# Hyena's first projection block, moved into the end of DeltaNet's preparation

## The chip, the cores and the metric

One core of a Trainium2 chip runs the whole program. The metric is device time in microseconds (us), the median of the runs; a profile of one execution stands beside it. Engines: PE (TensorE, with PEld for its weight loads), DVE (VectorE), ACT (ScalarE), POOL (GpSimd) and SP, which here only issues DMAs.

## The reference

One layer of a model with four token mixers. The input, normalised and modulated, is projected by `w_in`; its columns go to gated linear attention (GLA), Hyena, Mamba and DeltaNet. The mixers' outputs are concatenated and projected by `w_out`, and an expert layer follows. What matters here, for 1,024 latent tokens and 256 context tokens:

```
u_l = modulate(x, ...) @ w_in          # 768 of its columns are Hyena's
uc  = short_conv(u, conv_w, conv_b)    # three taps along the tokens
v, x1, x2 = jnp.split(uc, [256, 512])  # six blocks of 128 columns
h = hyena_filters(...)                 # a small MLP with three sines
z = x1 * long_conv(v, h...)            # then x2 * long_conv(z, ...)
# DeltaNet, per chunk of 128 tokens: a triangular solve, then a scan
sol = triangular_solve(m + I, rhs); step: s = s * decay + k_end^T v_new
```

## The kernel before, in words

The program is a row of stages. In a stage each engine has its own list of instructions, written out by hand and tied by semaphores; at a stage's end every engine drains, counts up one common semaphore and waits until all five have (lines 195 to 197). So a stage begins when its slowest engine is through. Three stages matter.

**dn_a, DeltaNet's preparation** (line 1882). There are 20 units n (10 chunks by 2 directions). For each unit PE makes k·k and q·k products, ACT the decay, DVE multiplies them into a tile `dn_ma` (lines 2074, 2082, 2086), and SP stores the tile to DRAM (`store(n)`, line 1903). Between, PE computes DeltaNet's output gate (`gate_product`), whose weights lie in blocks 4 and 5 of `yT`. POOL inverts the 32x32 diagonal blocks of the first eight units by substitution (lines 1874 and 1876), does 20 of 31 steps, and hands the rest to DVE. SP then stores the inverse (line 1836) and SP and ACT load it back as `dn_diag` (line 1845). After its last product PE runs 24 dummy matmuls on a constant table (`keep_busy`, line 233), each of them two records in the trace.

**dn_s, the scan** (line 2107): ten steps `st`. A step starts with `p5` (line 2184) on the loaded `dn_diag` and `dn_mT`. POOL meanwhile inverts the two later groups of units, of which the first is needed from step 4 on: SP waits for it, stores it (1836), loads `dn_diag` (1845), then `dn_mT` (1851), in this order.

**hy_c, Hyena's projection** (`project_conv`, line 516): six blocks of 128 columns, each in two chunks of 512 tokens. Every float32 product is three matmuls of rounded parts (high·high, high·low, low·high, lines 621 to 623), so a chunk is 24 matmuls of 128x128 by 512 and a block 48. ACT makes a block's high weights (599), DVE the low ones (608). ACT moves a chunk from PSUM to a line (757), starts the convolution (769), DVE adds two taps (814, 818), ACT finishes (`finish`, 727), PE turns the block to tokens (`to_tokens`, 583), DVE copies it (787).

Two other jobs run in the lists of hy_c. The norm of DeltaNet's output: DVE 871 to 885, then PE turns it (`norm.pe`, 893) into PSUM banks 3, 4, 6, 7, and ACT copies it out of them (`norm.act_out`, 860). PE waits for these copies before it uses one of the banks again (`norm.free`). And Hyena's filters (`FilterLayers`): `side.pe` (2694) waits for 21 small DMAs that SP issues one after another from the start of the stage (2673 to 2680), DVE takes the argument of the sine (2738 to 2748), ACT the sine (2725).

The order of ACT for block i: high weights of block i + 1, evacuation of the first chunk, `finish(i - 1)`, the sine `side.act(i - 1)`, evacuation of the second chunk, and in a set block `norm.act_out`. PE's order:

```
for i: both chunks of block i
       if i == ahead - 1: norm.pe          # ahead is 1
       to_tokens(i - 1);  side.pe(i)
```

Of the kernel before, what the change touches and what calls it, by code (L numbers as in the profile page):

```python
# [515 lines left out]
def project_conv(nc, S, A, name, blocks, plan, norm, side, ctx=True, weights=None, later=False, part=None, ring=None, w=None, w_low=None,  # L516
                 act_at=None):
# [14 lines left out]
    lo = [LAT_AT if x else CTX_AT for x in lat]  # L532
    with Stage(nc, name, "zeroed prod evac centre conv_ch conv_done tok_t tok_e cm_done w_hi w_lo "
# [54 lines left out]

        def w_high(i, k):

            return S.w_low[:, k, HY_COLS + P * (i % 2):HY_COLS + P * (i % 2) + P]

        def split_high(act, i):
            for j in QUARTERS if i == 0 else (None,):
                if i == 0:
                    act.wait_ge(weights[j], 16)
                ks = slice(0, KD) if j is None else slice(2 * j, 2 * j + 2)
                col = blocks[i]["col"]
                nc.scalar.activation(w_high(i, ks), S.w[:, ks, col:col + P], ACT.Copy).then_inc(s.w_hi, 1)

        def split_low(dve, i, quarters=range(4)):
            for x, j in enumerate(QUARTERS if i == 0 else (None,)):
                if x not in quarters:
                    continue
                dve.wait_ge(s.w_hi, x + 1 if i == 0 else i + 4)
                ks = slice(0, KD) if j is None else slice(2 * j, 2 * j + 2)
                col = blocks[i]["col"]
                nc.vector.tensor_tensor(S.w_low[:, ks, col:col + P], S.w[:, ks, col:col + P], w_high(i, ks).bitcast(F32),
                                        ALU.subtract).then_inc(s.w_lo, 1)

        def rounded(pe, i, c, out):
            out = out.rearrange("p (a b) -> p a b", a=2)
            t0 = chunks[c][0]
            a0 = (t0 - CTX) // CTX
            col = blocks[i]["col"]
            for x, k in enumerate([2 * j + e for j in QUARTERS for e in range(2)]):
                if c == mine[i][0] and (i == 0 and k % 2 == 0 or x == 0):
                    pe.wait_ge(s.w_lo, x // 2 + 1 if i == 0 else i + 4)
# [45 lines left out]
        def _(pe):  # L664
# [5 lines left out]
            def bank_free(i, c):  # L670
                if i >= 2 and base[i - 2] + sum(x <= c for x in mine[i - 2]):
                    pe.wait_ge(s.evac, base[i - 2] + sum(x <= c for x in mine[i - 2]))
                if i >= 1:
                    norm.free(s, pe, 3 * (i % 2) + c)

            for i, b in enumerate(blocks):
                for c in mine[i]:
# [4 lines left out]
                    if weights:  # L682
                        last = rounded(pe, i, c, S.ps[:, 3 * (i % 2) + c, :])
                    for k in range(0 if weights else KD):
                        last = nc.tensor.matmul(S.ps[:, 3 * (i % 2) + c, 0:n], (S.w if w is None else w)[:, k, b["col"]:b["col"] + P],
                                                S.hT[:, k, t0:t0 + n], start=(k == 0), stop=(k == KD - 1))
                    last.then_inc(s.prod, 1)
                if part:
# [18 lines left out]
        def _(act):  # L707
            if weights:
                split_high(act, 0)
# [19 lines left out]
            for i, b in enumerate(blocks):  # L729
                if weights and i + 1 < NB:  # L730
# [7 lines left out]
                for x, c in enumerate(mine[i]):  # L738
# [6 lines left out]
                    src = S.ps[:, 3 * (i % 2) + c, 0:n]  # L745
# [31 lines left out]
        def _(dve):  # L777
# [12 lines left out]
            if weights:  # L790
                split_low(dve, 0, range(3))
                norm.dve(s, dve, ch, lambda: split_low(dve, 0, range(3, 4)))
# [7 lines left out]
            for i, b in enumerate(blocks):  # L800
                if weights and i + 1 < NB:
                    split_low(dve, i + 1)
# [943 lines left out]
def deltanet(nc, S, A, norm):  # L1746
# [135 lines left out]
    with Stage(nc, "dn_a", "r_in*5 e0 e kb kb_v kbt kbc kbc_a em em_v kk qk mt at og og_out zeroed cleared taken sub d_st moved chain pchain") as s:  # L1882
# [3 lines left out]
        MA = [plan.take(f"dn_ma{i}", [P, 2, HEADS, P]) for i in range(DN_RING)]  # L1886

# [6 lines left out]
        def _(sp):  # L1894
# [43 lines left out]
        def _(pe):  # L1938
# [50 lines left out]
            keep_busy(nc, S, 6, 24)  # L1989

        @s.block.scalar
        def _(act):
            for n in range(N):
# [17 lines left out]
                if 2 <= n < N - 3:  # L2011
# [5 lines left out]
                    load(nc.scalar, n + 3)  # L2017
            act.wait_ge(s.zeroed, 1)
# [35 lines left out]
        def _(dve):  # L2054
# [39 lines left out]
            for n in range(HEAD, N):  # L2094
# [3 lines left out]
                if n == HEAD + LT - OG_AHEAD:  # L2098
# [3 lines left out]
                    last.then_inc(s.zeroed, 1)  # L2102
            dve.wait_ge(s.sub, 1)
# [547 lines left out]
class FilterLayers(Side):  # L2651
# [59 lines left out]
    def end_pe(self, s, pe):  # L2711
# [3 lines left out]
        for q in range(2):  # L2715
            self.nc.tensor.matmul(self.ps[0:1, q, 0:DG], self.h[self.rows(q), 0:1], self.w4[self.rows(q), 0:DG],
# [34 lines left out]
def hyena(nc, S, A, norm):  # L2751
# [5 lines left out]
    for b in range(6):  # L2757
# [12 lines left out]
                              weights=S.hy_w, later=True)  # L2770
# [32 lines left out]
    with Stage(nc, "hy_f", "tables turn_in d_in centre conv_1 conv_2 x2 taps tapped first skipped mixed even odd copied turned added_even "  # L2803
# [72 lines left out]
        def _(dve):  # L2876
            dve.wait_ge(win_in, 16)
            for n, lt in enumerate(ORDER_T):
# [7 lines left out]
                if n == 0:  # L2886
# [3 lines left out]
                    nc.vector.tensor_tensor(taps[0:1, 0, 1, :, :], S.ps[0:1, 0:2, 0:DG],  # L2890
# [1085 lines left out]
```

## Time and profile before

| | us |
|---|---|
| median of 3 runs | 1727.04 |
| lowest and highest | 1724.84, 1727.08 |
| the profiled execution | 1726.73 |
| its span, first to last instruction | 1724.9 |

PE is busy for 1541.6 us of the span (89%), DVE for 1214.7, ACT for 919.8 and POOL for 304.6. These are averages over stages with different limits; the stages of the change lie between 530 and 845 us. The times in the rows below are us from the start of the span; a row of the timeline gives start, length, engine, line and operation, the number of records (x), and in brackets the idle time before it with what ended it.

### The profile page before, as it was taken

To read this page: it belongs to the slowest core of one execution; us is meant where nothing else is said; L and a number is where in the kernel's file an instruction comes from. 1 tells how busy PE (TensorE), PEld (TensorE's weight loads), DVE (VectorE), ACT (ScalarE), POOL (GpSimd) and SP (SyncE) were. 2 spreads that over 40 slices of the span, in tenths; PEclk is the share of its full clock that TensorE was granted. 3 is DMA by queue.
4 is the path that set the end of the run, shared out by engine and by line. 5 is a ranking of instruction groups with operands and counts; after the bars stand their busy time and mean duration, and the time that the engine had idled before them with its cause. 6 is when DMAs were issued, how large, how long until landed. Compare 5 with 4: busy or idle time off the path is not lost. (4 is left out here: it accounts for less than half of the span.)

```text
span 1724.9 us, 21667 instructions
## 1 busy us (share of the span) xinstructions
PE 1541.6 (89%) x8270; PEld 1249.9 (72%) x8270; DVE 1214.7 (70%) x1409; ACT 919.8 (53%) x1310; POOL 304.6 (18%) x371
## 2 busy tenths in 40 slices
PE   6899999998997799999899896299999999999991
PEld 3686788787876678877377685178888888888871
DVE  4872754396656656666699655798888888888873
ACT  5441354375447376643110453177777777777753
POOL 0300410070005686000000361000100010001001
PEclk9999999998999899999999997599999999999996
DMA  9571310041018633410321443399999999999957
GB/s 346 167 267 44 133 50 1 3 153 59 7 32 241 212 94 104 129 36 1 122 98 50 161 146 120 137 368 391 375 395 397 399 384 390 397 394 387 383 212 219
DMA packets 109098, 345.13 MB, mean 200 GB/s; under 512 B 37501, under 2 KB 46998, under 8 KB 84419
## 3 DMA queue, kind: packets, MB, share of 16 engines
q1 hardware_dynamic: 99534, 320.34, 49.2%
q0 software_dynamic: 5328, 18.88, 4.6%
q10 hardware_dynamic: 4133, 4.53, 1.0%
q8 instruction: 66, 1.08, 0.3%
q14 instruction: 37, 0.30, 0.1%
HBM read 301.14 MB, written 37.32 MB: 196 GB/s over the span
## 5 line engine op out<-in xcount | busy, mean ns | idle before, releaser
L3721 DVE TENSOR_TENSOR w_lo<-w_raw,w_hi 128x2048 fp32r<-128x2048 f32 x192 | 438.1, 2291 | 64.0 <-ACT w_hi L3663 64.0
L3663 ACT ACTIVATE w_hi<-w_raw 128x2048 fp32r<-128x2048 f32 x192 | 368.1, 1918 | 145.4 <-PE ps L3608 132.9
L3606 PE MATMUL ps<-w_hi,xsT_hi 128*128 128x512 f32 x512 | 202.1, 395 | 1.1 <-DVE xsT_lo L3726 1.1
L3608 PE MATMUL ps<-w_hi,xsT_lo 128*128 128x512 f32 x512 | 199.8, 390 | 0.0
L3607 PE MATMUL ps<-w_lo,xsT_hi 128*128 128x512 f32 x512 | 199.5, 390 | 0.0
L3574 POOL DMA_INDIRECT moe_sum<-y,idx_col x15 | 30.3, 2020 | 461.2 <-ACT y L3683 430.2
L3606 PEld LDWEIGHTS ps<-w_hi,xsT_hi 128*128 128x128 f32 x512 | 96.3, 188 | 20.8 <-DVE xsT_lo L3726 1.5
L3608 PEld LDWEIGHTS ps<-w_hi,xsT_lo 128*128 128x128 f32 x512 | 96.1, 188 | 20.2
L3607 PEld LDWEIGHTS ps<-w_lo,xsT_hi 128*128 128x128 f32 x512 | 96.2, 188 | 19.2
L3606 PE MATMUL ps<-w_hi,hiddenT_hi 128*128 128x512 f32 x256 | 99.7, 390 | 0.6 <-DVE hiddenT_lo L3738 0.6
L3607 PE MATMUL ps<-w_lo,hiddenT_hi 128*128 128x512 f32 x256 | 99.6, 389 | 0.0
L3608 PE MATMUL ps<-w_hi,hiddenT_lo 128*128 128x512 f32 x256 | 99.6, 389 | 0.0
L3606 PEld LDWEIGHTS ps<-w_hi,hiddenT_hi 128*128 128x128 f32 x256 | 48.1, 188 | 11.0 <-DVE hiddenT_lo L3738 1.0
L3608 PEld LDWEIGHTS ps<-w_hi,hiddenT_lo 128*128 128x128 f32 x256 | 48.1, 188 | 10.0
L3607 PEld LDWEIGHTS ps<-w_lo,hiddenT_hi 128*128 128x128 f32 x256 | 48.1, 188 | 9.9
L655 PE MATMUL ps<-hT_lo,mb_w_hi 128*128 128x512 f32 x128 | 50.5, 395 | 0.0
L1876 POOL TENSOR_TENSOR dn_block_inv<-dn_block_inv,dn_block_tmp 128x247 f32<-128x247 f32 (+15 forms) x82 | 46.9, 572 | 6.4
L757 ACT ACTIVATE mb_c_line<-ps 128x512 f32<-128x512 f32 (+1 forms) x20 | 18.3, 917 | 52.8 <-PE ps L660 49.9
L3224 POOL TENSOR_TENSOR yT_lo<-yT,yT_hi_half 128x512 fp32r<-128x512 f32 x4 | 5.3, 1332 | 231.5 <-ACT yT_hi_half L3353 231.5
L1874 POOL TENSOR_TENSOR dn_block_tmp<-dn_block_l,dn_block_inv 128x247 f32<-128x247 f32 (+15 forms) x82 | 44.2, 539 | 6.4
L233 PE MATMUL ps<-tables 128*128 128x256 f32 x138 | 38.3, 439 | 6.0 <-DVEq L196 2.7
L1213 DVE SCALAR_TENSOR_TENSOR mod_acc<-w_mod_row,silu_cond,mod_acc 128x1024 f32<-128x1024 f32 x28 | 37.6, 1343 | 7.4 <-DMA w_mod_row<-in_w_mod 5.6
(619 smaller groups left out, 3643.0 us busy)
## 6 DMA issues: line engine op xcount, KB each, us to landing
w_raw<-in_moe_w_gate SPq DMA_DIRECT2D x64, 1024.0 KB, 6.8
w_raw<-in_moe_w_up SPq DMA_DIRECT2D x64, 1024.0 KB, 8.7
w_raw<-in_moe_w_down SPq DMA_DIRECT2D x64, 1024.0 KB, 9.1
w_mod_row<-in_w_mod SPq DMA_DIRECT2D x32, 512.0 KB, 4.9
w_mod<-in_w_mod SPq DMA_DIRECT2D x8, 1024.0 KB, 17.6
dn_ma<-dn_ma SPq DMA_DIRECT2D x16, 512.0 KB, 3.7
dn_mT<-dn_ma SPq DMA_DIRECT2D x20, 256.0 KB, 3.4
x_tile<-in_x SPq DMA_DIRECT2D x8, 512.0 KB, 15.7
```

The costliest lines, as they stand in the source:

```text
L233: nc.tensor.matmul(S.ps[:, bank, 0:256], S.t("ident"), S.tab[:, 0:256], start=True, stop=True)
L655: nc.tensor.matmul(pairs(c), ring[:, i % 2, k, :], S.h_low[:, k, t0:t0 + 512].rearrange("p (a b) -> p a b", a=2), start=False, stop=False)
L757: nc.scalar.activation(d, src, ACT.Copy).then_inc(s.evac, 1)
L1213: nc.vector.scalar_tensor_tensor(acc[:, i, :], wm[q % 4][:, :], S.silu_c[:, k, 0:1], acc[:, i, :], ALU.mult, ALU.add).then_inc(s.added, 1)
L1874: ch(ops.tensor_tensor(t, bl[:, j + 1:DB, j:j + 1].to_broadcast([P, i, c]), bd[:, j:j + 1, 0:c].to_broadcast([P, i, c]), ALU.mult))
L1876: last = ops.tensor_tensor(bd[:, j + 1:DB, 0:c], bd[:, j + 1:DB, 0:c], t, ALU.subtract)
L3574: pool.indirect_dma_start(A["moe_sum"], bass.IndirectOffsetOnAxis(ap=S.icol[:, u:u + 1], axis=0), y[:, :], None, compute_op=ALU.add).then_ ...
L3606: nc.tensor.matmul(out, h[:, kk, :], wh[w][:, c:c + 512], start=kk == 0, stop=False)
L3607: nc.tensor.matmul(out, h[:, kk, :], wl[w][:, c:c + 512], start=False, stop=False)
L3608: last = nc.tensor.matmul(out, l[:, kk, :], wh[w][:, c:c + 512], start=False, stop=kk == KD - 1)
L3663: nc.scalar.activation(wh[q % RING][:, :], S.raw[q % RAW][:, :], ACT.Copy).then_inc(s.hi, 1)
L3721: nc.vector.tensor_tensor(wl[q % RING][:, :], S.raw[q % RAW][:, :], wh[q % RING][:, :].bitcast(F32), ALU.subtract).then_inc(s.lo, 1)
```

## The change

Block 0 of Hyena's projection is computed in dn_a. Its weights (128 columns, 512 KB in pieces of 512 bytes) are loaded by SP behind `store(16)` into block 4 of `yT`; ACT makes the high part, DVE the low part in place, after its products and before its share of the substitution. PE does the 48 matmuls of 512 columns after its last product, into PSUM banks 6 and 7, and then 16 dummy matmuls in place of 24. ACT copies both banks to `hy_first_line` in SBUF, which nothing overwrites in the scan.

In hy_c block 0 becomes two dummy matmuls that only count the semaphore `prod`; ACT takes its chunks from `hy_first_line`. PE starts with block 1. `norm.pe` moves from behind block 0 to behind block 1 (`ahead` is 2), `side.pe(0)` from behind block 0 to between the two chunks of block 1, and the banks of the blocks are exchanged. The first tap of the filter goes to banks 2 and 3.

```
 project_conv(..., first=None):
+    start = 0 if first is None else 1
+        def bank(i, c): return 3 * ((i + start) % 2) + c
         # split_high, split_low, rounded: quarters for block `start`, not 0
-        ahead = 2 if part and lat[0] and lat[1] else 1
+        ahead = 2 if first is not None or part and lat[0] and lat[1] else 1
   PE:
             for i, b in enumerate(blocks):
+                if i < start:
+                    for c in mine[i]:
+                        nc.tensor.matmul(S.ps[:, 7, 0:256], S.t("ident"), S.tab[:, 0:256], start=True, stop=True
+                                         ).then_inc(s.prod, 1)
+                    continue
                 for c in mine[i]:
...
                     last.then_inc(s.prod, 1)
+                    if i == start == 1 and c == mine[i][0]:
+                        side.pe(s, pe, 0)
   ACT:
-                    src = S.ps[:, 3 * (i % 2) + c, 0:n]
+                    src = S.ps[:, bank(i, c), 0:n] if i >= start else first[:, t0 - CTX:t0 - CTX + n]
   ACT and DVE:
-                if weights and i + 1 < NB:
+                if weights and start < i + 1 < NB:
                     # split_high(i + 1), split_low(i + 1)
 deltanet, stage dn_a
+        hw, hw_low, hw_high = at_block(4, ...), at_block(4, ...), at_block(5, ...)
+        S.hy_first = nc.alloc_sbuf_tensor_at("hy_first_line", [P, SEQ], F32, offset=SBUF_END - 384 - SEQ * 4)
   SP:
                 store(n)
+                if n == N - 4:
+                    sp.wait_ge(s.og, LT - OG_AHEAD)
+                    sp.dma_start(hw[:, :, :], A["w_in"][0, :, HY0:HY0 + P].rearrange("(p k) n -> p k n", p=P)).then_inc(s.hy_in, 16)
   PE:
             pe.wait_ge(s.kbc_a, N - HEAD)
-            keep_busy(nc, S, 6, 24)
+            pe.wait_ge(s.og_out, LT - OG_AHEAD)
+            pe.wait_ge(s.hy_hi, 1)
+            for c in range(2):
+                for k in range(KD):
+                    nc.tensor.matmul(pair(c), hw_high[:, k, :], high(k, c), start=(k == 0), stop=False)
+                    nc.tensor.matmul(pair(c), hw_high[:, k, :], low(k, c), start=False, stop=False)
+            pe.wait_ge(s.hy_lo, 1)
+            for c in range(2):
+                for k in range(KD):
+                    last = nc.tensor.matmul(pair(c), hw_low[:, k, :], high(k, c), start=False, stop=(k == KD - 1))
+            last.then_inc(s.hy_prod, 1)
+            pe.wait_ge(s.mt, N - 1)
+            keep_busy(nc, S, 0, 16)
   ACT, behind its last unit and ahead of its load of dn_diag:
+            act.wait_ge(s.hy_in, 16)
+            nc.scalar.activation(hw_high[:, :, :], hw[:, :, :], ACT.Copy).then_inc(s.hy_hi, 1)
+            act.wait_ge(s.hy_prod, 1)
+            act.wait_ge(ma_st[(N - 1) % DN_RING], stored((N - 1) % DN_RING, N))
+            nc.scalar.activation(S.hy_first[:, :], S.ps[:, 6:8, :].rearrange("p a b -> p (a b)"), ACT.Copy).then_inc(s.hy_out, 1)
   DVE, behind its last product:
+            dve.wait_ge(s.hy_hi, 1)
+            nc.vector.tensor_tensor(hw_low[:, :, :], hw[:, :, :], hw_high[:, :, :].bitcast(F32), ALU.subtract).then_inc(s.hy_lo, 1)
             dve.wait_ge(s.sub, 1)
 FilterLayers.end_pe and hy_f: banks 2 + q in place of q
```

## Rows read from the trace of the kernel before

**Rows 1.** Timeline of PE, end of dn_a and start of dn_s.
```profile
576.08 12.23 PE L233 MATMUL ps<-tables 128*128 128x256 f32 x48
...
596.22 2.04 PE L2184 MATMUL ps<-dn_diag,dn_mT 128*128 128x128 f32 x8 [7.91 <-DMA dn_diag<-dn_d]
```

**Rows 2.** Timeline of DVE, end of dn_a.
```profile
575.87 0.68 DVE L2082 TENSOR_TENSOR dn_ma<-dn_rel,tables 128x512 f32<-128x512 f32 x1
...
582.21 0.40 DVE L1874 TENSOR_TENSOR dn_block_tmp<-dn_block_l,dn_block_inv 128x231 f32<-128x231 f32 x1 [4.94 <-POOL dn_block_inv L1876]
```

**Rows 3.** Timeline of POOL, end of dn_a.
```profile
576.02 1.03 POOL L1874 TENSOR_TENSOR dn_block_tmp<-dn_block_l,dn_block_inv 128x255 f32<-128x255 f32 x1
...
577.89 0.63 POOL L1874 TENSOR_TENSOR dn_block_tmp<-dn_block_l,dn_block_inv 128x252 f32<-128x252 f32 x1
```

**Rows 4.** Timeline of SP, end of dn_a: the store of unit 16, and the loads of dn_diag.
```profile
569.14 0.34 SPq L1903 DMA_DIRECT2D dn_ma<-dn_ma  x1
...
592.41 5.88 SPq L1845 DMA_DIRECT2D dn_diag<-dn_d  x12
```

**Rows 5.** Line 196, the drain that ends a stage, end of dn_a: durations in ns, then start.
```profile
L196 ACTq DRAIN  x1: 161/161/161, 594.4 to 594.4; - x1
```

**Rows 6.** DMA issues by line (KB each, median us to landing), around 566 and around 750.
```profile
dn_ma<-dn_ma SPq DMA_DIRECT2D x2, 512.0 KB, 3.4
...
hy_window<-in_window SPq DMA_DIRECT2D x1, 1024.0 KB, 5.5
```

**Rows 7.** Stretches of 1 us: length, busy by engine, then granted clock, DMA share, GB/s.
```profile
576.00:577.00 1.00, 1.00 (x6) 0.83 (x3) 0.96 (x2) 0.00 (x0) 0.98 (x1) 0.50 0.77 315
...
579.00:580.00 1.00, 1.00 (x6) 0.83 (x5) 0.00 (x0) 0.00 (x0) 0.90 (x2) 0.81 0.94 359
...
593.00:594.00 1.00, 0.00 (x0) 0.00 (x0) 0.00 (x0) 0.00 (x0) 0.00 (x0) 0.51 0.31 48
...
739.00:740.00 1.00, 1.00 (x4) 0.77 (x4) 0.97 (x3) 0.00 (x0) 0.00 (x0) 0.60 0.10 14
```

**Rows 8.** Timeline of PE in dn_s, step 3 to 4.
```profile
645.92 1.16 PE L2184 MATMUL ps<-dn_diag,dn_mT 128*128 128x128 f32 x8 [0.29 <-DMA dn_mT<-dn_ma]
```

**Rows 9.** Timeline of PE in hy_c, from its start to block 2.
```profile
735.56 2.90 PE L233 MATMUL ps<-tables 128*128 128x256 f32 x6 [1.76 <-PEq L209]
737.90 0.99 PE L621 MATMUL ps<-hT_hi_spare,w_mixer_lo 128*128 128x512 f32 x1
...
749.73 0.39 PE L623 MATMUL ps<-hT_hi_y,w_mixer_lo 128*128 128x512 f32 x1
749.96 1.91 PE L893 MATMUL ps<-tables,dn_o 128*128 128x128 f32 x16
751.80 1.98 PE L2694 MATMUL ps<-hy_feats,hy_fw 33*128 33x512 f32 x4
...
765.65 0.48 PE L621 MATMUL ps<-hT_hi_spare,w_mixer_lo 128*128 128x512 f32 x1
```

**Rows 10.** Timeline of SP in hy_c: the last of the small loads.
```profile
748.39 0.60 SPq L2680 DMA_DIRECT2D hy_fw<-in_hy_w  x1
```

**Rows 11.** A stretch of 0.25 us, columns as in rows 7.
```profile
750.50:750.75 0.25, 0.25 (x5) 0.25 (x4) 0.00 (x0) 0.25 (x2) 0.00 (x0) 1.00 0.02 0
```

**Rows 12.** Timeline of DVE in hy_c.
```profile
745.05 2.29 DVE L885 TENSOR_TENSOR dn_o<-dn_o,dn_og 128x2048 f32<-128x2048 f32 x1
747.26 1.22 DVE L608 TENSOR_TENSOR w_mixer_lo<-w_mixer,w_mixer_lo 128x1024 fp32r<-128x1024 f32 x1
...
756.75 0.75 DVE L2738 TENSOR_TENSOR hy_fw_both<-hy_fw 128x256 f32<-128x256 f32 x2
```

**Rows 13.** Timeline of ACT in hy_c.
```profile
750.65 2.42 ACT L860 ACTIVATE yT<-ps,norm_cols 128x512 f32<-128x512 f32 x4
...
763.82 1.06 ACT L2725 ACTIVATE hy_h<-hy_arg 128x1024 f32<-128x1024 f32 x1 [1.48 <-DVE hy_arg L2748]
764.98 0.60 ACT L757 ACTIVATE hy_c_line<-ps 128x512 f32<-128x512 f32 x1
```

More of the change, by code:

```diff
@@ L587, in project_conv, with bank @@
         QUARTERS = (0, 1, 2, 3)
+        def bank(i, c):
+            return 3 * ((i + start) % 2) + c
         def w_high(i, k):
@@ L593, in split_high @@
         def split_high(act, i):
-            for j in QUARTERS if i == 0 else (None,):
-                if i == 0:
+            for j in QUARTERS if i == start else (None,):
+                if i == start:
                     act.wait_ge(weights[j], 16)
@@ L616, in rounded @@
             for x, k in enumerate([2 * j + e for j in QUARTERS for e in range(2)]):
-                if c == mine[i][0] and (i == 0 and k % 2 == 0 or x == 0):
-                    pe.wait_ge(s.w_lo, x // 2 + 1 if i == 0 else i + 4)
+                if c == mine[i][0] and (i == start and k % 2 == 0 or x == 0):
+                    pe.wait_ge(s.w_lo, x // 2 + 1 if i == start else i - start + 4)
                 high = S.h_high[k][:, a0:a0 + 2, :]
@@ L673, in bank_free @@
                 if i >= 1:
-                    norm.free(s, pe, 3 * (i % 2) + c)
+                    norm.free(s, pe, bank(i, c))
             for i, b in enumerate(blocks):
+                if i < start:
[3 more added lines that the diff above has]
+                    continue
                 for c in mine[i]:
@@ L708, in _ @@
             if weights:
-                split_high(act, 0)
+                split_high(act, start)
             if part:
@@ L790, in _ @@
             if weights:
-                split_low(dve, 0, range(3))
-                norm.dve(s, dve, ch, lambda: split_low(dve, 0, range(3, 4)))
+                split_low(dve, start, range(3))
+                norm.dve(s, dve, ch, lambda: split_low(dve, start, range(3, 4)))
             elif part and lat[0]:
@@ L800, in _ @@
             for i, b in enumerate(blocks):
-                if weights and i + 1 < NB:
+                if weights and start < i + 1 < NB:
                     split_low(dve, i + 1)
@@ L1881, in deltanet @@
     plan = Plan(nc, mark)
-    with Stage(nc, "dn_a", "r_in*5 e0 e kb kb_v kbt kbc kbc_a em em_v kk qk mt at og og_out zeroed cleared taken sub d_st moved chain pchain") as s:
+    with Stage(nc, "dn_a", "r_in*5 e0 e kb kb_v kbt kbc kbc_a em em_v kk qk mt at og og_out zeroed cleared taken sub d_st moved chain pchain "
+                            "hy_in hy_hi hy_lo hy_prod hy_out") as s:
         R = [plan.take(f"dn_rel{i}", [P, HEADS, P]) for i in range(5)]
@@ L2715, in end_pe @@
         for q in range(2):
-            self.nc.tensor.matmul(self.ps[0:1, q, 0:DG], self.h[self.rows(q), 0:1], self.w4[self.rows(q), 0:DG],
+            self.nc.tensor.matmul(self.ps[0:1, 2 + q, 0:DG], self.h[self.rows(q), 0:1], self.w4[self.rows(q), 0:DG],
                                   start=True, stop=True)
@@ L2769, in hyena @@
     line, conv = project_conv(nc, S, A, "hy_c", blocks, Plan(nc, SBUF_END - 384 - CONV_BYTES), norm, side, ctx=False,
-                              weights=S.hy_w, later=True)
+                              weights=S.hy_w, later=True, first=S.hy_first)
     assert side.end <= SBUF_END - 384 - CONV_BYTES
```

17 lines of the change are left out of this document (11 added, 6 removed).

## The prediction

> **What bounds the kernel now.** I read the timelines of the five engines around the two places that the change touches, then the granted clock there, then the waits of the scan between them.
>
> End of dn_a. PE is the engine with time to spare: its last product is out at 576.1, dummy matmuls follow until 588.3, and its next real one starts at 596.22, released by the load of `dn_diag` [rows 1]. What ends last is another chain: POOL's substitution, DVE's share of it from 582.21 (DVE sat idle 4.94 us before it) [rows 2], the store and the load of the inverse [rows 4], and with the load's issue on ACT the stage, at 594.4 + 0.16 = 594.6 [rows 5]. PE's dummies end 6 us ahead of that.
>
> The scan dn_s is PE and its partners in turn, but at step 4 PE waits 0.29 us for `dn_mT` [rows 8]. By the order of SP's list that load stands behind the inverse that POOL makes from the start of the stage. So POOL's chain, from the stage's start to step 4, has no slack: a later start of dn_s arrives at step 4 whole.
>
> hy_c. From 737.90 on PE goes from block to block [rows 9], so a block taken away looks like a block won. But two other chains run beside block 0. SP issues the small loads of the filters one by one; the last is out at 748.39 + 0.60 = 748.99 [rows 10] and its data moves until about 750.5 [rows 11]; `side.pe` starts at 751.80 without an idle [rows 9], so today block 0 hides the loads. And DVE is busy with the norm until 745.05 + 2.29 = 747.34 [rows 12].
>
> **The change part by part.**
>
> *PE in dn_a.* Matmuls of 512 columns follow each other at 749.96 - 749.73 = 0.23 at the full clock [rows 9]. The clock is not full here: it is at half (0.50) in 576 to 577 and rises at 579.4, since the slice from 579 has 0.81 [rows 7]; ahead of it PE had only scattered products. Dummy records take (737.90 - 735.56)/6 = 0.39 at half [rows 9]; of the 48 before, 8.5 went by until 579.4 and 39.5 in the 8.9 us after, 0.226 each [rows 1]. The ratio is 1.73, so a matmul of 512 columns takes 0.40 at half. The 48 new ones: 8.3 until 579.4, the other 39.7 x 0.23 = 9.1, end at 588.5. Then 16 dummies are 32 records x 0.226 = 7.2: PE is through at 595.7, its drain (0.16 as ACT's, [rows 5]) at 595.9. That is later than 594.6: **PE's dummy tail now ends the stage, +1.3**.
>
> *When the weights come.* SP issues them behind `store(16)`, at 569.14 + 0.34 = 569.5 [rows 4]. A transfer of their size lands in 3.4, one with as many pieces (1,024) and twice the bytes in 5.5 [rows 6]; a queue behind `store(16)` (until 572.5) may add up to 3.0. So 572.9 to 578.0; ACT's pass over 128x1024 adds 1.06 [rows 13]; PE could start between its own 576.1 and 579.1. I take 575.0 + 1.06 = 576.1, no wait, by the row with the same pieces. High end: +3.0 more. The stores behind are waited for by nothing that ends last in this stage.
>
> *DVE and POOL.* The low part is one pass of 1.22 [rows 12], inside DVE's 4.94 of idle. But POOL substitutes at that time, and a step of it that overlaps a DVE pass of 0.68 over two SBUF tiles [rows 2] took 1.03 where its like takes 0.63 [rows 3]: 0.40 per 0.68, so 0.7 for 1.22, on the chain that ended the stage. That chain then ends at 595.3, still ahead of PE's 595.9. It is the low end of this part: +0.7 if PE were early.
>
> The Trainium skill, page "SBUF — State Buffer", section "Who interferes with whom", says that a DVE instruction with two SBUF inputs and a GpSimd instruction that reads SBUF exclude each other and the later one blocks fully. By that rule the low end would be up to 1.2 in place of 0.7; the sum stays, PE ending later either way. The 0.40 in [rows 3] is less than a full pass, as a step that meets the second half of one would show.
>
> ACT's copy of both banks (about 1.06, from 588.7) is done before its load of `dn_diag`, which comes after 592.4 [rows 4]: nothing, unless the weights are 3 late.
>
> *dn_s.* PE comes warm into its first step: 8 records took 2.04 [rows 1] against 1.16 at the full clock [rows 8]. This gain ends at step 4, where POOL's later start counts: +1.3 stays.
>
> *hy_c*, in times of the old trace. Two dummies for block 0 are 4 records at 0.39: block 1 starts at 737.90 + 1.6 = 739.5. The clock rises at 739.8 (0.60 in that slice, [rows 7]); 24 matmuls, one of them slow: first chunk out at 745.2. Now comes `side.pe(0)`, and its loads are there only at 750.5 to 751.8. I take 750.7. **PE stands still for 5.5 us.** After PE's stop at 588.3 [rows 1] the granted clock was at half in the slice from 593 [rows 7], 4.7 later, so I take half here: the four records, 1.98 before [rows 9], take 3.4, done at 754.1.
>
> From there one chain, each link in the order of its engine: DVE's argument, 756.75 to 763.82, 7.07 [rows 12, 13], until 761.3 with 0.1 for the signal; ACT's sine, 1.16 until its next instruction, 762.4; the second chunk of block 1, which stands behind the sine in ACT's list, 0.60, 763.0; the four copies of `norm.act_out`, 2.42, 765.4 [rows 13]. `to_tokens(0)` needs the banks that the third and fourth copy free. PE itself is long through (block 1 at 759.9, `norm.pe` 1.91 more, 761.8 [rows 9]). After the last copy four transposes, 1.91/4 = 0.48: block 2 starts at 765.9. Before, it started at 765.65 [rows 9]. **So of the 11 us of block 0 nothing is left: +0.3.** Bounds: loads at 750.5 and a full clock give -1.3; 751.8 and half give +1.4. From block 2 on the order is the old one.
>
> The other edits (banks, first tap, evacuation from SBUF, the window's load behind `norm.pe`) cost nothing: 128x512 passes on ACT while it would wait for PE, and a load of 5.5 [rows 6] that hy_f needs only after 818.
>
> *Sum.* 1.3 + 0.3 = +1.6. The profiled execution took 1726.73, so 1728.3; the median of the runs is 0.31 above it, 1728.6. I forecast 1728.5: no change that can be told, which for this kernel means within 0.2%, 3.45 us (1723.6 to 1730.5).
>
> **The rivals.**
>
> *B, the clock stays up in the new wait.* Against: the slice from 593. For: 4.7 there and 5.5 here are not far apart, and one fall is all that the rows show. Then 1.4 less: 1727.1.
>
> *C, the weights come late; it ends slower.* In dn_a, each us after 576.1 at which ACT's high part is ready moves PE's tail, the stage and by POOL's chain everything. It decides from 1.9 late on (landing at 576.9 or later), where 1730.5 is passed; at the bound, 3.0, it is 1731.6. For: the queues are busy then, with `store(16)` just ahead. Against: equal bytes land in 3.4.
>
> *E, a second fall of the clock.* PE idles about 3.0 us ahead of `to_tokens(0)` (761.8 to 764.8). A clock at half for 4.2 us, as at the start of hy_c (735.56 to 739.8), would cost 4.2 x (1 - 1/1.73) = 1.8: 1730.3.
>
> *D, the block is won.* If neither loads nor sine bound, PE would go on: 745.2 + 2.0 + 5.5 + 1.9 + 0.9 = 755.5 for block 2, -10.1, in all -8.8: 1718. With the loads alone in time, the chain would start from DVE's norm at 747.3 and save at most 6.6, in all -5.3. Against: SP's list is not touched, and its last issue stands at 748.99 [rows 10]. Only a misread order leaves room for it.
>
> **How the numbers follow.** A, as worked out, 0.53; its own range is 1726 to 1731. B 0.15, C 0.12, E 0.12, D 0.08. The range leaves out most of D and the end of C and takes in the spread of the runs: 1724.6 to 1732.3. Slower by over 0.2%: C, half of E, and 0.04 of A, 0.22. Faster: D without its mildest forms, 0.07. The same: 0.71.
>
> **What would show it.** In dn_a, PE's dummy records end last, past 595, and the drain of PE, not of ACT, releases the other engines; POOL's steps around 577 to 579 are longer. In dn_s, PE's wait for `dn_mT` at step 4 has grown by about a microsecond. In hy_c, an idle of 5 to 6 us stands in the middle of block 1, ended by the last small load; the granted clock after it is half; block 2 starts 30 us after the stage did, as before. Wrong would be: no idle between the chunks of block 1 (then D), a stage end of dn_a at 594.6 or before, or a block 2 that starts more than 2 us earlier or later after its stage's start than 765.65 - 735.56 = 30.1.

## The result, and the profile after

| | median of the runs (lowest to highest) | ratio to before, 95% interval | profiled execution: time, span, granted clock |
|---|---|---|---|
| before | 1726.79 (1724.84 to 1730.82), 15 runs | | 1726.73, 1724.9, 0.948 |
| changed | 1733.26 (1729.11 to 1735.39), 15 runs | 1.0029 [1.0021, 1.0037] | 1734.59, 1732.8, 0.943 |

The change made the kernel slower, by 1727.04 x 0.0029 = 5.0 us (3.6 to 6.4); the means of the runs lie 5.1 apart, the medians 6.5. I had forecast no change that can be told, which meant within 0.2%; the loss is beyond that. On 1727.04 it makes 1732.0, at the very end of the stated range (1732.3) and a little past the end of case C (1731.6); the median itself, 1733.26, lies above the range. The profiled execution lies 1.33 above its median, so the stages below add up to more than 5.0.

To see where, I cut both traces at four places that the engines pass in any version: the start of POOL's widest substitution step (128x256, in dn_a), POOL's first memset of dn_s, its first memset of hy_c, and SP's load of `hy_dft` that opens the stage after. Stage starts are 574.16, 594.65, 735.52, 818.51 before and 573.33, 598.26, 742.16, 825.52 after. So dn_a from that step on grew from 20.49 to 24.93 (+4.44), the scan from 140.87 to 143.90 (+3.03), hy_c from 82.99 to 83.36 (+0.37). What lies ahead of the first mark is 0.83 shorter, what lies behind the last 0.89 longer; nothing was changed in either, and both differ by more than this between the traces of the other runs below. The sum, 7.90, is the difference of the spans.

**End of dn_a.** The timeline of the changed kernel (start, duration, engine, line, operation; in brackets the idle before it and what ended it):

```profile
568.69 0.55 SPq L1942 DMA_DIRECT2D hy_w_first<-in_w_in  x1
576.74 1.06 ACT L2053 ACTIVATE hy_w_first_hi<-hy_w_first 128x1024 fp32r<-128x1024 f32 x1 [5.74 <-DMA hy_w_first<-in_w_in]
577.77 0.68 POOL L1888 TENSOR_TENSOR dn_block_inv<-dn_block_inv,dn_block_tmp 128x252 f32<-128x252 f32 x1
577.83 1.70 DVE L2143 TENSOR_TENSOR hy_w_first_lo<-hy_w_first,hy_w_first_hi 128x1024 fp32r<-128x1024 f32 x1 [1.39 <-ACT hy_w_first_hi L2053]
577.94 0.77 PE L2015 MATMUL ps<-hT_hi_spare,hy_w_first_hi 128*128 128x512 f32 x1 [2.65 <-ACT hy_w_first_hi L2053]
578.53 1.48 POOL L1886 TENSOR_TENSOR dn_block_tmp<-dn_block_l,dn_block_inv 128x247 f32<-128x247 f32 x1
591.11 7.07 PE L233 MATMUL ps<-tables 128*128 128x256 f32 x32
592.80 1.82 ACTq L1857 DMA_DIRECT2D dn_diag<-dn_d  x4
598.26 0.95 POOL L1873 MEMSET dn_block_inv<- 128x1024 f32 x1 [16.04 <-PEq L196]
598.41 1.13 PE L2225 MATMUL ps<-dn_diag,dn_mT 128*128 128x128 f32 x8 [0.23 <-PEq L196]
601.11 1.13 PE L2225 MATMUL ps<-dn_diagT,dn_mT 128*128 128x128 f32 x8 [1.57 <-DVE dn_diagT L2420]
```

The DMA issues of 566 to 580 (KB each, median us to landing):

```profile
dn_ma<-dn_ma SPq DMA_DIRECT2D x5, 512.0 KB, 4.2
hy_w_first<-in_w_in SPq DMA_DIRECT2D x1, 512.0 KB, 8.0
```

The store of `dn_ma` that SP issues 1.9 behind the weights (570.56), and the same store before (571.40):

```profile
dn_ma<-dn_ma SPq DMA_DIRECT2D x1, 512.0 KB, 7.2
dn_ma<-dn_ma SPq DMA_DIRECT2D x1, 512.0 KB, 3.3
```

The clock where PE begins (columns as in [rows 7]):

```profile
578.00:580.00 2.00, 2.00 (x5) 1.61 (x6) 1.53 (x1) 0.00 (x0) 1.92 (x2) 0.50 0.98 349
580.00:582.00 2.00, 2.00 (x6) 1.52 (x6) 0.00 (x0) 0.00 (x0) 1.76 (x4) 0.50 0.99 289
```

This is one chain. The weights land 8.0 us after the issue; ACT's pass takes 1.06; PE, idle 2.65, starts at 577.94, 578.77 in times of before, where 576.1 was forecast [rows 1]. Until 582 its clock is granted at half (0.50, 1.2 GHz). Its dummies end at 598.18, and POOL, like the other engines, is released by PE's drain (`PEq L196`), where ACT's ended the stage before [rows 5]. ACT had issued its last load of `dn_diag` at 594.62. POOL's step beside DVE's low pass took 1.48 where its like took 0.63 [rows 3].

**The scan.** PE at the first products of steps 3 (635.07) and 4 (650.81), changed kernel:

```profile
632.70 0.43 PE L2269 MATMUL ps<-dn_z,dn_invT 64*64 64x128 f32 x2 [0.48 <-ACT dn_z L2392]
633.32 1.82 PE L2269 MATMUL ps<-dn_z,dn_invT 64*64 64x128 f32 x14 [0.19 <-ACT dn_z L2392]
635.07 2.03 PE L2225 MATMUL ps<-dn_diag,dn_mT 128*128 128x128 f32 x8
650.81 2.07 PE L2225 MATMUL ps<-dn_diag,dn_mT 128*128 128x128 f32 x8 [1.46 <-DMA dn_mT<-dn_ma]
652.67 1.69 PE L2225 MATMUL ps<-dn_diagT,dn_mT 128*128 128x128 f32 x8
```

And before, ahead of step 3:

```profile
631.05 1.08 PE L2228 MATMUL ps<-dn_z,dn_invT 64*64 64x128 f32 x14 [0.19 <-ACT dn_z L2351]
```

Before, the scan began at half (2.04, [rows 1]) and came to step 4 with an idle of 0.29 and the full clock (1.16, [rows 8]). Now it begins at the full clock (1.13 at 598.41). The clock falls for the first time ahead of step 3 (1.82 at 633.32 where the trace before has 1.08, then 2.03), behind idles of 0.48 and 0.19 that stood there before too. At step 4 PE idles 1.46 and comes out at half once more (2.07).

**hy_c**, changed kernel:

```profile
742.16 0.10 POOL L558 MEMSET hy_c_line<- 128x1 f32 x1 [58.38 <-POOLq L209]
746.19 0.58 PE L626 MATMUL ps<-hT_hi_spare,w_mixer_lo 128*128 128x512 f32 x1
754.15 0.60 SPq L2721 DMA_DIRECT2D hy_fw<-in_hy_w  x1
756.89 3.78 PE L2735 MATMUL ps<-hy_feats,hy_fw 33*128 33x512 f32 x4 [4.87 <-DMA hy_fw<-in_hy_w]
760.59 0.79 PE L626 MATMUL ps<-hT_hi_spare,w_mixer_lo 128*128 128x512 f32 x1
767.77 1.06 ACT L2766 ACTIVATE hy_h<-hy_arg 128x1024 f32<-128x1024 f32 x1 [8.89 <-DVE hy_arg L2789]
768.99 1.91 PE L905 MATMUL ps<-tables,dn_o 128*128 128x128 f32 x16
769.19 0.60 ACT L769 ACTIVATE hy_c_line<-ps 128x512 f32<-128x512 f32 x1 [0.36 <-PE ps L628]
769.68 2.42 ACT L872 ACTIVATE yT<-ps,norm_cols 128x512 f32<-128x512 f32 x4
771.66 1.23 PE L584 MATMUL ps<-tables,hy_c_act 128*128 128x128 f32 x8 [0.77 <-ACT yT L872]
772.65 0.48 PE L626 MATMUL ps<-hT_hi_spare,w_mixer_lo 128*128 128x512 f32 x1
```

The clock at the fall and at the next rise:

```profile
756.00:757.00 1.00, 0.11 (x1) 0.11 (x1) 0.49 (x1) 0.47 (x1) 0.00 (x0) 0.69 0.11 41
757.00:758.00 1.00, 1.00 (x2) 0.48 (x3) 0.00 (x0) 0.98 (x2) 0.00 (x0) 0.50 0.00 0
766.00:767.00 1.00, 1.00 (x5) 0.80 (x4) 1.00 (x1) 0.00 (x0) 0.00 (x0) 0.69 0.00 0
```

Block 1 starts 4 us into the stage; after its first chunk PE idles 4.87 until the last small load is there; the filter's matmul runs at half (3.78), and so does most of block 1's second chunk, to about 766.6. The sine starts at 767.77 and is through at 768.83; ACT then idles 0.36 for that chunk, which PE ends only then. The four copies of `norm.act_out` behind it end at 772.1, and block 2 starts at 772.65, 30.49 after the stage, where it was 30.13 [rows 9].

### The profile page after: what moved, and what is told of

Its sections match the earlier page's. It is cut to its first block and busy times, and to the rows that moved or that the text cites. A ratio compares the mean times of both kernels' runs of the same rounds, so it can differ in the third digit from the quotient of the medians.

```text
span 1732.8 us, 21648 instructions
## 1 busy us (share of the span) xinstructions
PE 1544.4 (89%) x8258; PEld 1250.9 (72%) x8258; DVE 1210.2 (70%) x1409; ACT 920.8 (53%) x1311; POOL 306.1 (18%) x371
## 3 DMA queue, kind: packets, MB, share of 16 engines
q8 instruction: 66, 1.08, 0.3%
## 5 line engine op out<-in xcount | busy, mean ns | idle before, releaser
L3648 PEld LDWEIGHTS ps<-w_lo,hiddenT_hi 128*128 128x128 f32 x256 | 48.2, 188 | 10.1
L3607 POOL DMA_INDIRECT xs<-h,idx_col x16 | 24.2, 1510 | 95.4 <-DVE idx_col L3803 59.4
```

Of the source, the lines that this page charges most:

```text
L3607: pool.indirect_dma_start(xs[:, :], None, A["h2"], bass.IndirectOffsetOnAxis(ap=S.icol[:, e:e + 1], axis=0)).then_inc(S.xs_in, 16)
L3648: nc.tensor.matmul(out, h[:, kk, :], wl[w][:, c:c + 512], start=False, stop=False)
```

## The experiments

The theory: PE is late at the end of dn_a because the weights land late, and its tail then ends the stage; PE's full clock at the start of the scan makes it wait at step 4, where the clock falls; in hy_c the order of three queues around the filter's sine holds block 2. The rivals: the chain POOL, SP, ACT itself is later; the scan's own tiles land later; PE's idle, or DVE's work, costs the block.

All experiments in one table. The stages are cut at the four marks above; "product" is the duration of PE's 8 matmuls at the start of the scan and at step 4, "idle" that before the latter. Each row's trace is one execution; the ratio is over all runs. e8 ran once.

| | ratio to before | dn_a | first product | idle at step 4 | product there | scan | hy_c |
|---|---|---|---|---|---|---|---|
| before | | 20.49 | 2.04 | 0.29 | 1.16 | 140.87 | 82.99 |
| changed | 1.0029 [1.0021, 1.0037] | 24.93 | 1.13 | 1.46 | 2.07 | 143.90 | 83.36 |
| e1 no tail | 1.001 [1.0, 1.002] | 21.54 | 2.05 | 0.99 | 1.16 | 140.97 | 83.72 |
| e2 early weights | 1.0004 [0.9991, 1.0018] | 20.80 | 2.05 | 0.61 | 1.16 | 141.59 | 81.98 |
| e3 split loads | 1.0018 [1.0009, 1.0028] | 23.48 | 1.13 | 2.14 | 2.08 | 142.94 | 79.87 |
| e4 order | 0.9973 [0.9962, 0.9984] | 25.09 | 1.13 | 2.66 | 2.07 | 143.27 | 73.47 |
| e5 early + order | 0.9951 [0.9938, 0.9964] | 20.79 | 2.04 | 1.27 | 1.75 | 142.37 | 74.24 |
| e6 dn_a only | 1.0036 [1.0022, 1.005] | 24.86 | 1.13 | 2.21 | 1.82 | 143.30 | 82.59 |
| e7 busy at step 4 | 1.0019 [1.0009, 1.003] | 24.30 | 1.13 | none | 1.13 | 141.40 | 82.96 |
| e8 whole rows | | 26.20 | 1.13 | 2.88 | 1.60 | 144.04 | 82.67 |
| e9 no low part | 1.0015 [1.0006, 1.0025] | 20.69 | 1.13 | 2.80 | 2.06 | 144.20 | 83.84 |
| e10 e5, no tail | 0.9948 [0.9934, 0.9961] | 20.54 | 2.04 | 0.77 | 1.16 | 141.07 | 74.31 |
| e12 before, warm | 1.0011 [1.0, 1.0021] | 20.49 | 1.85 | none | 1.16 | 141.80 | 82.47 |
| e13 PE's order only | 1.0035 [1.0022, 1.0047] | 23.36 | 1.13 | 0.28 | 1.16 | 140.77 | 84.58 |

### Which link ends dn_a

**e1, without the tail.**

```diff
             pe.wait_ge(s.mt, N - 1)
-            keep_busy(nc, S, 0, 16)
```

> The changed kernel without the 16 dummy matmuls that PE runs behind the block's products at the end of the preparation. Theory (PE's late tail ends the stage): the stage then ends with the chain DVE, SP, ACT, some 3.4 us earlier than in the changed kernel (594.8 instead of 598.2 on its trace), and the whole is about 1730 us, 1.0018 of before. Rival (that chain itself was pushed out by the added load and passes): the stage ends where it did and the whole stays at 1733. Second rival (the dummies keep TensorE's clock): the granted clock falls at the start of the scan and the 3.4 us are lost again there.

```profile
580.67 1.50 POOL L1886 TENSOR_TENSOR dn_block_tmp<-dn_block_l,dn_block_inv 128x252 f32<-128x252 f32 x1
598.48 0.95 POOL L1873 MEMSET dn_block_inv<- 128x1024 f32 x1 [12.64 <-ACTq L196]
```

ACT's drain ends the stage again, 3.4 earlier: 21.54 instead of 24.93. The 1.05 that stay over before are, to 0.87, POOL's step beside DVE's pass (1.50 against 0.63). The clock at the start of the scan fell as the second rival said (2.05), and it cost nothing: the scan is 140.97. That pointed to the scan.

**e2, weights early**, in another area, six steps sooner; the memset of that area had to move behind DVE's low pass.

```diff
-                if n == N - 4:
-                    sp.wait_ge(s.og, LT - OG_AHEAD)
+                if n == HEAD:
                     sp.dma_start(hw[:, :, :], ...
```

> The changed kernel with the block's 512 KB of weights loaded some six steps earlier, by SP, into another part of SBUF, so that they lie there when PE comes to them; the memset of that part moves behind DVE's low pass. Theory (the landing of 8.0 us made PE wait 2.65 us and put it on the half clock): the weights are there, PE starts its products about 2.6 us earlier, at the full clock if the wait was what let it fall (2 us more), and the stage ends 2.6 to 3.4 us earlier than in the changed kernel: about 1729.8 us, 1.002 of before. Rival (the products start when the chain's last factors are split, and PE's wait only changes its name): no change, 1733. Second rival (an early load pushes out the loads of the chain's own tiles): the loop before it gets longer by up to 3 us.

```profile
573.26 0.50 PE L2015 MATMUL ps<-hT_hi_spare,hy_w_first_hi 128*128 128x512 f32 x1
595.19 0.95 POOL L1873 MEMSET dn_block_inv<- 128x1024 f32 x1 [12.34 <-ACTq L196]
```

PE starts without an idle and at the full clock, and the stage ends by ACT's drain, 0.31 later than before. Not all of PE's earlier start is the load: with the memset (2.11 us of DVE's time) out of the way, PE's last products of the loop ended 3.1 earlier too, counted from POOL's widest step. Late weights are the cause in the changed kernel's trace, but not the only way to its time: in e3, e4, e6, e8 and e13 the loop of PE, ACT and DVE itself ended 1.5 to 2.3 later behind POOL's widest step, PE idled only 0 to 1.3 for the weights, and the stage still took 23.4 to 26.2. In e4 and e6 the lag, seen in DVE's passes, stands 10 us ahead of that step already, before the weights' load is issued; its cause was not found.

**e8, whole rows**: the load reads 4 KB pieces from other rows of `w_in` instead of 512-byte pieces, so block 0 is computed with wrong weights.

> The changed kernel, but the 512 KB for the block are read from 128 rows of w_in in pieces of 4 KB instead of 512 bytes: other numbers, so the Hyena block is computed with wrong weights and only the time counts. Theory (the small pieces make the load slow): it lands in 4 to 5 us, as the other 512 KB loads around it do, instead of 8.0 (6.5 to 6.9 in three other runs), PE starts its products about 2 us earlier without a wait, and PE's tail ends the stage 2 to 3 us sooner. Rival (the other transfers in flight at that moment make it slow): it still takes 6.5 to 8 us.

```profile
hy_w_first<-in_w_in SPq DMA_DIRECT2D x1, 512.0 KB, 7.0
```

It still took 7.0. The same load took 8.0 in the changed kernel and 6.1 to 7.3 in the seven other runs that issue it there; six steps earlier, in e2, e5 and e10, it took 5.5 to 6.5. So the size of the pieces isn't the cause. The store behind the load overlaps with it and is long as well: 5.1 to 7.3 in the nine traces with the load in this place, 3.3 before and 4.9 in e12, which has the old code there. The traffic around it is what is left as the cause; no run took it away. The Trainium skill, page "DMA: Bandwidth & Descriptors", section "Specifications", gives 512 bytes as the smallest piece for full rate; that 4 KB pieces landed no sooner agrees.

**e9, without the low part** of the weights: DVE's pass and 16 of the 48 matmuls left out, the block computed less exactly.

> The changed kernel without the third of the block's three products: DVE's pass over the weights' low part and the 16 matmuls behind it are left out, so that the block is computed less exactly. Theory (two prices: the pass takes 0.87 us from POOL's chain while both run, and 16 matmuls of 0.23 us are in PE's tail): POOL's step beside the pass takes 0.6 us again, PE's tail ends 3.6 us earlier, and the preparation ends with its own chain as before, 20.5 to 20.8 us behind POOL's widest step instead of 24.9; the scan as without the tail or as with it, depending on whether PE is still busy at its start. About 1729 us or 1727. Rival (POOL's delay comes from the DMA traffic): POOL's step still takes 1.5 us, and the stage ends at 21.5 us.

```profile
575.50 0.62 POOL L1886 TENSOR_TENSOR dn_block_tmp<-dn_block_l,dn_block_inv 128x247 f32<-128x247 f32 x1
```

```profile
591.94 1.13 PE L2219 MATMUL ps<-dn_diag,dn_mT 128*128 128x128 f32 x8 [1.55 <-DMA dn_diag<-dn_d]
...
643.41 2.06 PE L2219 MATMUL ps<-dn_diag,dn_mT 128*128 128x128 f32 x8 [2.80 <-DMA dn_mT<-dn_ma]
```

POOL's step is 0.62 again, so its delay is DVE's pass and not the transfer, and dn_a ends 0.20 from before. And the scan, behind a stage that ends in time, is 3.3 longer than before: the stage's lateness is not what lengthens it. PE's dummies ended 0.6 ahead of the scan here, it started at the full clock (1.13), idled 2.80 at step 4 and came out at half (2.06).

**e6, dn_a's part alone**: the block is also computed in hy_c, as before (`first=` not passed), and the copy stays unused.

> Only the preparation's part of the change: the block's products, passes, load and copy are all made there, but Hyena's projection computes all its blocks itself, as before, so the copy is unused. Theory (the loss arises in the preparation and, through the scan behind it, in the scan; Hyena's projection gives back nothing and costs nothing): preparation +4.4 us against before, scan +2 to +3, projection 83.0 as before; about 1732.5 to 1733.5 us, as the changed kernel. Rival (the loss is in Hyena's projection, the stall of 4.87 us at the small loads): 1727 to 1728 us here.

1.0036: the whole loss, with hy_c at 82.6. It arises in dn_a and dn_s.

### What the scan lost

**e7, PE kept busy at step 4.**

```diff
             def p5(st, d):
                 n, t, b, i = unit(st, d)
+                if (st, d) == (4, 0):
+                    pe.wait_ge(s.zc, n - 1)
+                    keep_busy(nc, S, b, 6)
                 pe.wait_ge(mt_in[i], 16 * (st // 2 + 1))
```

> The changed kernel with 6 dummy matmuls of 256 columns in front of the scan's step 4, where PE waited 1.5 to 2.7 us for dn_mT and came out of the wait at the half clock. Theory (PE, at the full clock from the stage's first instant, runs ahead of POOL's chain, waits there, and the clock's fall in that wait costs the scan some 1.5 us): step 4 starts at the same place, 51.5 to 52.5 us after the scan's start, its first products take 1.16 us instead of 2.07, and the scan is 1.3 to 1.7 us shorter: 141.5 instead of 143; the whole about 1731.5 us. Rival (the scan is longer because the tiles of step 4 land later, whatever the clock): step 4's products are faster, but the scan stays at 143 us.

```profile
644.65 2.86 PE L233 MATMUL ps<-tables 128*128 128x256 f32 x12
647.35 1.13 PE L2228 MATMUL ps<-dn_diag,dn_mT 128*128 128x128 f32 x8
```

Step 4 starts at 647.35 - 595.10 = 52.25 into the scan, nearly as late as in the changed kernel (52.55), but at the full clock, and the scan is 141.40. The table says the same from the other side. From step 4 to the end of the scan take 89.2 to 89.7 in the seven traces whose product there has the full clock, and 90.9 to 91.8 in the seven where it doesn't: the fall costs some 1.9 in the mean. In the changed kernel it is 1.75 of the 3.03; the other 1.28 is step 4 itself coming later, 52.55 instead of 51.27. PE isn't what came later: start less idle, it was ready for step 4 at 51.09, before at 50.98. The load of `dn_mT` was. SP issued it 47.95 into the scan, 47.73 before, and the two loads landed in 4.2 instead of 3.6.

So the theory fits the changed kernel's own trace only in part: the first fall, ahead of step 3, had eaten the gain of the warm start, and PE did not come early to step 4. In e3, e4, e6, e8 and e9, which begin warm and keep the clock until then, it does: PE is ready at 49.6, waits 2.1 to 2.9, and the clock falls in that wait. In these five and e7 SP's eight small loads ahead of `dn_mT` took 4.4 to 5.1 us to issue, in the other eight traces 3.6 to 4.3; so a PE that is ahead and a later `dn_mT` go together. Why, is open.

**e12, the kernel before with a warm start**: 12 more dummy matmuls at the end of its dn_a.

> The kernel before, with 12 more dummy matmuls (24 records, 5.4 us) at the end of its preparation, so that PE ends some 0.5 us ahead of the stage instead of 6 and comes to the scan at the full clock; nothing else of the change. Theory (a warm start of the scan is no gain, since step 4 waits for POOL's chain anyway, and a loss, since PE waits there long enough to fall to the half clock): preparation 20.5 as before, the scan's first products 1.13 us instead of 2.04, at step 4 a wait over 1.4 us and products of about 2 us, scan 142.5 to 144 instead of 140.9; about 1728.7 us, 1.0015. Rival (the changed kernel's longer scan comes from its late stage, its added transfers or its tiles): the scan is 140.9 or, by the warm start, about 1 us shorter; 1725.5 to 1726.5.

```profile
597.44 1.85 PE L2184 MATMUL ps<-dn_diag,dn_mT 128*128 128x128 f32 x8 [2.56 <-DMA dn_diag<-dn_d]
```

Inconclusive: PE idled 2.56 after the dummies and began at half after all (1.85), so what was to be tested did not happen. The clock fell once more at the end of step 0 (step 1's product took 2.00), again behind idles of 0.48 and less, and PE came to step 4 without an idle. e9 is the run that shows the wait and the fall behind a stage that ends in time.

### What holds block 2 in hy_c

**e3, split loads**: 6 of the 21 small loads issued by ACT, behind its first high passes.

> The changed kernel with 6 of the 21 small loads of the filter network issued by ACT instead of SP at the start of Hyena's projection, so that SP's last one leaves some 3.5 us sooner. Theory (PE stands still 4.87 us inside the projection for the small loads, and the filter's first sine behind it holds block 2): the stall falls to about 1 us, block 2 starts 3.5 to 4 us earlier within the stage, and the time is 1729.5 us (1.0016 of before). Rival (block 2 waits for the weights, split and normalisation in DVE, or for ACT's convolution of block 1, whatever the filter does): the stall shrinks and block 2 stays, 1733. The issues cost ACT about 6 times 0.6 us at the start of the stage, which its high passes wait behind: up to 3.6 us later if that is on the path.

```profile
750.20 1.98 PE L2736 MATMUL ps<-hy_feats,hy_fw 33*128 33x512 f32 x4 [1.53 <-DMA hy_fw<-in_hy_w]
763.76 1.95 PE L584 MATMUL ps<-tables,hy_c_act 128*128 128x128 f32 x8 [2.54 <-ACT yT L873]
```

PE's idle falls from 4.87 to 1.53, block 2 starts 26.35 into the stage, 4.1 sooner, and hy_c is 3.5 shorter: the loads are the head of the chain. PE still idles 2.54 for `norm.act_out` at its end.

**e13, PE's order alone**: the filter's matmul behind block 1's second chunk.

```diff
-                    if i == start == 1 and c == mine[i][0]:
+                    if i == start == 1 and c == mine[i][-1]:
                         side.pe(s, pe, 0)
```

> Of the new order in Hyena's projection only PE's part: the filter's first matmul behind block 1's second chunk instead of its first, DVE and ACT as in the changed kernel. Theory (the sine's place in ACT's queue ahead of block 1's second chunk and of the copies to tokens holds block 2, through the chain small loads, filter's matmul, DVE's 7 us of argument, sine): PE's stall of 4.87 us goes, the filter's matmul ends about 1 us earlier than with the stall, and block 2 starts 29.0 to 30.0 us into the stage instead of 30.5; the time 1731 to 1732. Rival (PE's stall itself is what the block is lost to): block 2 at 25.6, 1727.

```profile
755.63 1.97 PE L905 MATMUL ps<-tables,dn_o 128*128 128x128 f32 x16
766.22 1.96 PE L584 MATMUL ps<-tables,hy_c_act 128*128 128x128 f32 x8 [8.63 <-ACT yT L872]
767.83 0.77 PE L626 MATMUL ps<-hT_hi_spare,w_mixer_lo 128*128 128x512 f32 x1
```

```profile
762.80 1.06 ACT L2766 ACTIVATE hy_h<-hy_arg 128x1024 f32<-128x1024 f32 x1 [8.57 <-DVE hy_arg L2789]
```

PE's idle is gone from block 1 and stands, 8.63 long, ahead of block 2, which starts 30.33 into the stage as with the stall. A little later than my 29 to 30, and far from the rival's 25.6: PE's stall was not what the block was lost to. The copies of `norm.act_out` did end 0.8 sooner within the stage; PE gave most of that back, for behind an idle of 8.63 it came out at half (1.96 for the transposes instead of 1.23), and hy_c is 84.58.

This run also begins its scan warm behind a late stage and loses nothing in it (140.77):

```profile
599.57 1.54 PE L2225 MATMUL ps<-dn_diagT,dn_mT 128*128 128x128 f32 x8 [1.57 <-DVE dn_diagT L2420]
```

The clock fell already here, in step 0; PE was ready for step 4 at 51.09, idled 0.28 and kept the full clock.

**e4, the whole order**: e13, and DVE splits block 2's weights ahead of block 1's convolution, and ACT runs the sine behind the first copies.

```diff
+                        if i > 1 or not start:
                             side.act(s, act, i - 1)
...
                                      scale=S.pcols[:, w1:w1 + 1]).then_inc(s.centre, 1)
+                if i == start == 1:
+                    side.act(s, act, 0)
```

> The changed kernel with another order in Hyena's projection: PE takes the filter's first matmul behind block 1's second chunk instead of its first; DVE splits block 2's weights ahead of block 1's convolution; ACT runs the filter's first sine behind the first copies to tokens. Theory (the order of those three queues, not the amount of work, holds block 2 at 30.4 us into the stage): block 2 starts about 8 us earlier in the stage, and the time is about 1725 us, 0.999 of before, or less if later waits on the filter don't take it back. Rival (the filter network, which then runs later, is itself the path): block 2 starts earlier, but the last block or the next stage waits for the filter, and the time stays at 1733 or grows.

```profile
753.60 1.98 PE L2738 MATMUL ps<-hy_feats,hy_fw 33*128 33x512 f32 x4
758.19 1.24 PE L584 MATMUL ps<-tables,hy_c_act 128*128 128x128 f32 x8 [0.71 <-ACT yT L875]
759.18 0.48 PE L626 MATMUL ps<-hT_hi_spare,w_mixer_lo 128*128 128x512 f32 x1
```

```profile
762.68 1.06 ACT L2769 ACTIVATE hy_h<-hy_arg 128x1024 f32<-128x1024 f32 x1 [1.62 <-DVE hy_arg L2792]
```

Block 2 starts 759.18 - 738.58 = 20.60 into the stage, 9.9 sooner; the sine now comes 3.5 after block 2's first matmul, and nothing later waits for it: hy_c is 9.9 shorter. This is the block of 11 us, won back.

**e5 and e10, the version that beats both**: e2 and e4 together, with and without the tail.

> The changed kernel with the early load of the weights and the new order in Hyena's projection together. Both theories hold if the gains add: the preparation 20.8 us behind POOL's widest step, as with the early load alone (before 20.5), the scan 141.6 as there (PE comes cold to its start), the projection 73.5 instead of 83.0, as with the new order alone. Sum against before +0.3 +0.7 -9.5 = -8.5: 1717.8 us, 0.995. Rival (the two gains share a cause, such as a clock that falls later): 1721, as with the new order alone.

> The same without the 16 dummy matmuls behind the block's products. Theory (with the weights there early PE is through at 584 and the dummies end 4 us ahead of the stage, so they neither cost nor help): as the one with them, 1717.8 us, 0.995. Rival (the dummies keep the scan's first steps faster): up to 1 us more here.

0.9951 and 0.9948, medians 1717.98 and 1715.71 against 1726.59: the gains add (0.0025 for e2 and 0.0056 for e4 against the changed kernel, 0.0078 for e5). With and without the tail can't be told apart in the ratios. In e5 the clock still fell at step 4 (idle 1.27, product 1.75), in e10 it did not.

## Why it came out so, step by step

**PE's tail ends dn_a: right, mis-sized.** +1.3 was forecast, +4.44 came. The step that failed is the landing of the weights: "I take 575.0 + 1.06 = 576.1, no wait, by the row with the same pieces". By that row it takes 5.5 us. The load took 8.0, and 6.1 to 8.0 in all runs that issued it at this place; PE started 2.67 later than forecast, inside the bound of +3.0 that I had set from the queue ahead. This is case C, to which I gave 0.12. The other 0.5 is mostly the half clock, which held longer than in [rows 7]: from the first product to the first dummy it took 13.2 instead of 12.4. "The queues are busy then" stood in the text as what speaks for C; the row of a load at a calm moment should not have outweighed it. And "its own 576.1" is not fixed either: in five other traces the loop itself was 1.5 to 2.3 later.

**DVE beside POOL: right.** 0.7 was forecast, 0.86 to 0.87 measured, hidden behind PE's tail as forecast. DVE's own pass became longer as well, 1.70 instead of 1.22. The Trainium skill, page "SBUF — State Buffer", section "Who interferes with whom", has the later of the two block fully, up to 1.2 here. The trace agrees with that order, each being the later one once: DVE's pass began 0.06 behind the start of one step of POOL (577.77 to 578.45) and became 0.48 longer, and POOL's next step began inside that pass and became 0.86 longer. In e8, where DVE's pass began as that step of POOL was ending, it took 1.23 and POOL's next step 1.60.

**The scan: the step "This gain ends at step 4, where POOL's later start counts: +1.3 stays" is half right.** The later start did stay, and the gain of the warm start was gone by step 4. But "PE's wait for `dn_mT` at step 4 has grown by about a microsecond" (0.29 to 1.46) came true by luck: in this trace PE was not earlier at step 4, a fall of the clock ahead of step 3 had cost it the gain, and the wait grew because `dn_mT` was there 1.28 later. The wait that I had meant stands in e3, e4, e6, e8 and e9. What I did not ask is what PE's clock does in it. It fell, and the scan lost 1.75 more; the other 1.28 is the later `dn_mT`. An engine made faster ahead of a bound only waits longer there, and on this engine a longer wait had a price of its own. I had weighed such a second fall (case E) for hy_c alone.

**hy_c: right, +0.37 for +0.3.** Idle of 4.87 for 5.5, the filter's matmul at half, 3.78 for 3.4, block 2 at 30.49 for 30.4. That the sum meets so closely is luck: the six traces with this code in hy_c (changed, e1, e2, e7, e8, e9) lie between 81.98 and 83.84, the three with the old (before, e6, e12) between 82.47 and 82.99. The chain loads, filter, argument, sine, copies was a bound, as e3, e4 and e13 show link by link. "PE itself is long through" was wrong: the half clock held for some 10 us and not for the filter's matmul alone, PE ended block 1 at 27.0 into the stage instead of 759.9 - 735.56 = 24.3, and so it was through 0.3 behind the sine. That cost only 0.36, as the sine came when it was forecast; freeing the sine without PE was not run. Case B (clock stays up) is refuted by 3.78, case D by the stall, though its price was near: in e4 block 2 starts 9.5 sooner than before, 10.1 was said. Case E's wait did not arise: PE idled 0.77 ahead of `to_tokens(0)` and not 3.0. In e13, where it idled 8.63 there, the clock did fall.

**The sum.** 1.3 + 0.3 was forecast for three stages that lost 4.44 + 3.03 + 0.37 in the profiled execution and 5.0 over the runs. By the likeliest case, no change that can be told, the forecast missed; what it named in dn_a and hy_c was there, and the size came out at case C for the reason that C gave, with the scan's loss, which no case had, on top. Open: why the loop of dn_a lags behind POOL in some traces, why the loads ahead of step 4 differ, and how often the clock falls at which step. Whether these falls are why runs of one kernel lie up to 10 us apart (e13: 1726.84 to 1737.06) is not shown.

## What to carry to other kernels

Work put into an engine's wait brings its inputs along: price the transfer by what is in flight at that moment, not by one like it at a calm one, and look who ends the stage if it comes late. Work taken away from an engine is won only as far as the next thing in each queue allows; here it took another order on three engines, with no work saved, to win the 10 us. And before warming an engine up, look for the next place where it waits for somebody else.

## What the runs showed that I had not expected

- A load of 512 KB landed in 6.1 to 8.0 us, with pieces of 512 bytes or 4 KB alike, and the store of that size issued behind it in 5.1 to 7.3; the five stores of 566 to 580 in the changed kernel, that one among them, took 4.2 in the median.
- A two-input DVE pass and the POOL steps around it both got longer, 1.22 to 1.70 and 0.62 to 1.48: first DVE's pass waited for POOL's step, then POOL's next step for the pass.
- In a scan that keeps PE busy otherwise, idles of 1.27 to 2.88 us at step 4 were followed by a half clock in all seven traces that had one, those up to 0.99 in none of five. The length of the idle alone doesn't settle it: behind 1.57 in step 0 the clock fell in e13, and not in the changed kernel, e3, e4, e6, e7 and e8; and two falls (changed kernel ahead of step 3, e12 ahead of step 1) came with no idle over 0.48 in the 10 us before.
- The profiled executions came to POOL's widest step at 570.2 to 576.9 us, with the same or nearly the same code ahead of it. Stages compare better than spans.
